# A decoder trunk's mixer loop, opened PSUM banks and first X tile: three edits in the order of TensorE's work

## The chip, the cores and the metric

The kernel runs on one core of one Trainium2 chip. The metric is the device time in microseconds of one execution, the median of three runs. One execution was also profiled, and every row below comes from that one.

## What is computed

Two layers of a decoder trunk on 256 tokens of width 1024, all in float32:

```python
for i in range(DEPTH):                       # DEPTH = 2
    mix = token_mixer(x, positions, w_in[i], w_attn_proj[i], w_ret_proj[i], ret_gn_g[i], ret_gn_b[i], w_out[i])
    x = layer_norm(DN_ALPHA * x + mix, ln1_g[i], ln1_b[i])
    ple = sigmoid(x @ w_ple_gate[i]) * (p[i] @ w_ple_proj[i])
    x = layer_norm(DN_ALPHA * x + conv_ffn(x, w_up[i], conv_w[i], conv_b[i], w_down[i]) + ple, ln2_g[i], ln2_b[i])
```

The token mixer projects x with one wide matrix. From the columns it makes a dilated windowed attention (three groups of queries, keys and values for 8 heads of 128) and a chunked retention with rotary positions (4 heads, values 512 wide, a group norm, a SiLU gate). Both results go through a projection of their own, are gated by sigmoids, added, and go through w_out. The feed-forward part has 2 x 2816 hidden columns, a causal convolution of width 3, a GELU gate and w_down.

## The kernel before

**Products.** A float32 product is made of three products of split operands: each operand is held as a rounded high part (`_hi`) and the rest (`_lo`), and `split_product` issues high x high, high x low and low x high into one PSUM accumulation. These are lines L1013 to L1015 of nearly every row.

**Chunks.** The weights are streamed in chunks of 1 MB (1024 x 256). A ring of three slots holds `raw`, `w_hi` and `w_lo`. SyncE's DMA queue loads a chunk when the slot's low part was made from the chunk three before it (`lo_ready`), ScalarE rounds it (`to_hi`, L358) once the chunk's last product on the old contents is done (`chunk_done`), VectorE subtracts (`to_lo`, L596), and TensorE runs 48 products of 256 columns on it (`transposed`, `by_token`). Each engine has its own program, written out by hand with semaphores; on every engine the order of the text is the order of the work.

**Stages of a layer.** First the mixer, `mixer(l, j)`, for four values of j (two attention heads and one retention head each). j = 0 is written out, j = 1 to 3 are a loop of the hardware (`Fori`), 15 chunks a pass. Then the merge (gates, projections and w_out; a loop of two passes between written-out parts, `gate`, `mixers`, `from_mid`), a layer norm, the per-layer embedding with its gate, and the MLP (`up`, `from_mid`; a loop of eight passes of 120 products), then the second layer norm.

**PSUM.** `bank[0..3]` take the products of the chunks in turn, `acc[0..3]` the attention's and the retention's small products, the transposes and the sums over w_out and w_down. Retention's two tiles of 128 tokens are in `bank[3]` and `acc[3]`.

**The end of a mixer pass on TensorE.** Behind the last chunk (c = 14) `transpose_prob(1)` turns the second head's probabilities: nine transposes (L1130) of 128 columns into `acc[0..2]`. ScalarE copies them to `probT` (`copy_probT(1)`, L413) as its pass's last work. In the next pass, behind chunk 0, TensorE's `finish` turns the retention's result, eight transposes (L1098) into `acc[2]` and `acc[3]`, and then forms attention's output from `probT` (12 products of float32 operands, L1103 and L1105). ScalarE's `finish` at c = 1 scales the retention's result (L381), copies the attention's (L387) and, once VectorE has multiplied by the gate (L702), makes `ret_hi` (L391); VectorE makes the low parts.

**Clears.** `clear` (L1053) multiplies a block of zeros into a bank of 512 columns with `start=True`, so that all later products can add. It runs on `acc[0..3]` ahead of the merge and ahead of the MLP, and on `bank[2]` at the head of each of the four calls of `mixers`: 12 times a layer.

**The start.** SyncE issues, in this order, the identity (64.5 KB), X's first tile, half of chunk 0, its other half, X's second tile, and chunks 1 and 2. TensorE waits for a tile of X, turns it (L1083), runs four products on zeros (`keep_clock`), waits for the second tile, turns it, and starts chunk 0.

Of the kernel before, what the change touches and what calls it, by code (L numbers as in the profile page):

```python
# [22 lines left out]
P = 128  # L23
# [68 lines left out]
def program(nc, x, xT, positions, w_in, w_attn_proj, w_ret_proj, w_out, w_up, w_down,  # L92
            w_ple_gate, ple_operands, ln_rows, feature_params, constants, out):
    ctx = ExitStack()
    with ctx:
# [90 lines left out]
        acc = [ctx.enter_context(nc.psum_tensor(f"acc{i}", [P, 512], F32)) for i in range(4)]  # L186

# [47 lines left out]
        def _(sp):  # L235
# [21 lines left out]
            def mixer_loads(l, g, j, c_from):  # L257
# [91 lines left out]
        def _(act):  # L349
# [26 lines left out]
            def finish(l, j, done):  # L376

                act.wait_ge(ret_yT_done, done)
                act.wait_ge(feat_in, 16 * DEPTH)
                for k in range(4):  # L380
                    ins = nc.scalar.activation(ret_t[:, k, :], acc[2 + k // 2][:, (k % 2) * SEQ:(k % 2 + 1) * SEQ],  # L381
                                               ACT.Identity, scale=feat[:, l, bass.ds(j * 4 + (PC_GG + k), 1)],
                                               bias=feat[:, l, bass.ds(j * 4 + (PC_GB + k), 1)])
                ins.then_inc(ret_affine, 1)
                for a in range(2):
                    act.wait_ge(pv_done, done * 2 - 1 + a)
                    nc.scalar.activation(attn_hi[:, bass.ds(j * 2 + a, 1), :],  # L387
                                         acc[a][:, 0:SEQ].rearrange("p (a b) -> p a b", a=1),
                                         ACT.Copy).then_inc(attn_hi_ready, 1)
                act.wait_ge(ret_gated, done)  # L390
                nc.scalar.activation(ret_hi[:, bass.ds(j * 4, 4), :], ret_t, ACT.Copy).then_inc(ret_hi_ready, 1)  # L391
# [5 lines left out]
            def mixer(l, j):  # L397
# [12 lines left out]
                def copy_probT(a):  # L410
                    act.wait_ge(probT_done, it2 + a + 1)
                    for i in range(NG):
                        ins = nc.scalar.activation(probT[:, a, i, :], acc[i][:, 0:384], ACT.Copy)  # L413
                    ins.then_inc(probT_copied, 1)

                first = isinstance(j, int)
                for c in range(C_MIX):
                    if not (first and c == 0):
                        to_hi(l, g, r, c + 2)
                    if c == 1 and not first:  # L420
                        finish(l, value(j - 1), it)
# [15 lines left out]
                    if c == 12:  # L437
                        copy_probT(0)
# [8 lines left out]
                copy_probT(1)  # L447
# [13 lines left out]
            for l in range(DEPTH):  # L461
# [12 lines left out]
                for c in range(5):  # L474
                    to_hi(l, g, r, c + 2)
                    if c == 1:
                        finish(l, NJ - 1, (l + 1) * NJ)
                        act.wait_ge(ret_lo_ready, (l + 1) * NJ)
                    if c < 2:
                        copy_out(g, c, c, sig[:, c, :], func=ACT.Sigmoid)  # L480
# [105 lines left out]
        def _(dve):  # L586
# [112 lines left out]
            def finish(j, done):  # L699

                dve.wait_ge(ret_affine, done + 1)
                nc.vector.tensor_tensor(ret_t, ret_t, silu, ALU.mult).then_inc(ret_gated, 1)  # L702
                for a in range(2):
# [5 lines left out]
                dve.wait_ge(ret_hi_ready, done + 1)  # L709
                nc.vector.tensor_tensor(ret_lo[:, bass.ds(j * 4, 4), :], ret_t,  # L710
                                        ret_hi[:, bass.ds(j * 4, 4), :].bitcast(F32),
                                        ALU.subtract).then_inc(ret_lo_ready, 1)

            def mixer(l, j):
# [52 lines left out]
                for c in range(C_MIX):  # L767
# [14 lines left out]
                    if c == 1 and not first:  # L782
                        finish(value(j - 1), it)
# [35 lines left out]
            for l in range(DEPTH):  # L819
# [21 lines left out]
                for c in range(5):  # L841
                    to_lo(l, g, c + 2)
                    if c == 1:
                        finish(NJ - 1, (l + 1) * NJ)
# [160 lines left out]
        def _(pe):  # L1005
# [14 lines left out]
            def transposed(l, g, c, b, src_hi, src_lo, k0=0, start=True, stop=True):  # L1020
# [3 lines left out]
                for m in range(2):  # L1024
                    for k in range(KT):
# [3 lines left out]
                                            start and k == 0, stop and k == KT - 1 and (start or m == 1))  # L1029
# [30 lines left out]
            def mid_tile(hi, lo, t, slot, part=None, parts=2):  # L1060

                for h in range(2):
                    for k in range(2):
# [4 lines left out]
                                            hi[:, o:o + 512], lo[:, o:o + 512], False, part is not None and k == 1)  # L1068
# [4 lines left out]
            def from_mid(l, g, c, n):  # L1073
# [4 lines left out]
                mid_tile(hi, lo, 0, 0)  # L1078
                mid_tile(hi, lo, 1, 0).then_inc(chunk_done, 1)
# [12 lines left out]
            def finish(done):  # L1092

                pe.wait_ge(ret_y_ready, done)
                pe.wait_ge(probT_copied, done * 2)
                for t in range(TT):
                    for k in range(4):
                        ins = nc.tensor.transpose(acc[2 + k // 2][:, (k % 2) * SEQ + t * P:(k % 2) * SEQ + (t + 1) * P],  # L1098
                                                  ret_y[:, t, k * P:(k + 1) * P], ident)
                ins.then_inc(ret_yT_done, 1)  # L1100
                for a in range(2):
# [7 lines left out]
            def mixer(l, j):  # L1109
# [15 lines left out]
                def transpose_prob(a):  # L1125
                    pe.wait_ge(prob_ready, it2 + a + 1)
                    for i in range(NG):

                        for o, src in enumerate((i * P, 384 + i * 256, 384 + i * 256 + P)):
                            ins = nc.tensor.transpose(acc[i][:, o * P:(o + 1) * P], prob[:, src:src + P], ident)  # L1130
                    ins.then_inc(probT_done, 1)

                for c in range(C_MIX):
                    b = c % 3
                    if first and c < 3:
                        if c:
                            continue
                        if l == 0:
# [3 lines left out]
                            token_half(l, 0, 0, 0, range(4))  # L1142
                            weights_ready(g, 0)
# [23 lines left out]
                    if c == 0:  # L1167
                        finish(it)
# [5 lines left out]
                    if c == 11:  # L1174
# [7 lines left out]
                        transpose_prob(0)  # L1182
# [13 lines left out]
                    if c == 14:  # L1196
                        transpose_prob(1)
# [5 lines left out]
            for t in range(TT):  # L1203
                pe.wait_ge(x_in[t], 16)
                for h in range(2):
                    transpose_half(0, t, h)
                if t == 0:
                    keep_clock(4)
            for l in range(DEPTH):
# [44 lines left out]
                finish((l + 1) * NJ)  # L1254
                gate(g, 1, 1, 0)
                pe.wait_ge(ret_lo_ready, (l + 1) * NJ)
                pe.wait_ge(attn_lo_ready, (l + 1) * 2 * NJ + 2)
                pe.wait_ge(ret_affine, (l + 1) * NJ + 1)
# [122 lines left out]
```

## Time and profile before

| | |
|---|---|
| median of three runs | 1559.73 us (1558.87 to 1561.86) |
| the profiled execution's own time | 1560.72 us |
| its span, first to last instruction | 1558.9 us |
| TensorE busy (PE) | 1534.0 us, 98% of the span |
| VectorE (DVE), ScalarE (ACT) busy | 919.5 us, 744.2 us |
| the core's DMA engines | 50.5% busy on the weight queue, mean 171 GB/s |
| mean granted TensorE clock | 0.998 |

The profile's clock starts with the first instruction, and all times of rows are microseconds on it. The profiled execution's time is 1.8 us more than its span. A matmul row shows a duration that includes its passage through the array, while the next one starts earlier: for the time that TensorE needs, the steps between starts are to be read, 0.12 us for a product of 256 columns. A release called "issue" is an engine's idle time for which no other engine and no transfer accounts.

### The profile page before, as it was taken

What the parts mean: (1) busy time and instruction counts of PE and PEld (TensorE: products, weight loads), DVE (VectorE), ACT (ScalarE), POOL (GpSimd) and SP (SyncE); (2) the same over time, 40 slices, a digit from 0 to 9 for tenths busy, and PEclk for the clock granted to TensorE, in tenths of its full rate; (3) what the DMA queues carried; (4) which work ended last, traced back from release to release, by engine and by line L of the source; (5) the groups of instructions that cost most, each with busy time, mean ns of one, the idle gap of its engine ahead of it and who ended that gap; (6) DMA issues with size and microseconds to landing.
All of it is one profiled execution on the core that took longest, in us unless ns stands there. A gap on an engine that the chain in (4) does not pass through costs nothing.

```text
span 1558.9 us, 27887 instructions
## 1 busy us (share of the span) xinstructions
PE 1534.0 (98%) x11770; PEld 1485.0 (95%) x11770; DVE 919.5 (59%) x1001; ACT 744.2 (48%) x783; POOL 22.9 (1%) x23
## 2 busy tenths in 40 slices
PE   8999999999999999999999999999999999999998
PEld 8999999999999989999999999999999999899997
DVE  5564553745644486666865646555465445776677
ACT  5454444444533345556534544534445333465553
POOL 0000000000000010000000000000000000100000
PEclk9999999999999999999999999999999999999999
DMA  8544535445446555556445454454453564655551
GB/s 289 180 137 164 185 110 189 136 154 172 147 155 212 177 199 178 197 181 216 162 162 166 160 163 162 135 178 137 148 169 129 181 211 162 216 189 176 181 198 65
DMA packets 231492, 266.09 MB, mean 171 GB/s; under 512 B 4192, under 2 KB 221792, under 8 KB 230880
## 3 DMA queue, kind: packets, MB, share of 16 engines
q1 hardware_dynamic: 231248, 264.44, 50.5%
q8 instruction: 86, 1.41, 0.4%
q10 hardware_dynamic: 144, 0.13, 0.1%
q14 instruction: 14, 0.11, 0.0%
HBM read 263.50 MB, written 1.05 MB: 170 GB/s over the span
## 4 chain that ended last, share of the span: by engine, by line
PE 93%; DVE 4%; issue 1%; ACT 1%; DMA 1%; SPq 0%; DVEq 0%
PE bank L1013 26%; PE bank L1014 26%; PE bank L1015 26%; PE acc L1013 3%; PE acc L1014 3%; PE acc L1015 3%; PE acc L1103 1%; PE acc L1121 1%; DVE w_lo L596 1%; PE acc L1130 1%; PE acc L1118 1%; PE acc L1105 1%; DVE stat L618 1%; DMA X<-x 1%; DVE X L641 0%
## 5 line engine op out<-in xcount | busy, mean ns | idle before, releaser
L596 DVE TENSOR_TENSOR w_lo<-raw,w_hi 128x2048 fp32r<-128x2048 f32 x241 | 551.6, 2291 | 446.9 <-ACT w_hi L358 446.6
L1013 PE MATMUL bank<-xT_hi,w_hi 128*128 128x256 f32 x2240 | 637.2, 284 | 0.0
L1015 PE MATMUL bank<-xT_hi,w_lo 128*128 128x256 f32 x2240 | 633.8, 283 | 0.0
L1014 PE MATMUL bank<-xT_lo,w_hi 128*128 128x256 f32 x2240 | 633.8, 283 | 0.0
L358 ACT ACTIVATE w_hi<-raw 128x2048 fp32r<-128x2048 f32 x243 | 463.9, 1911 | 156.3 <-PE bank L1015 98.0
L1013 PEld LDWEIGHTS bank<-xT_hi,w_hi 128*128 128x128 f32 x2240 | 429.8, 192 | 2.0 <-DVE w_lo L596 0.4
L1014 PEld LDWEIGHTS bank<-xT_lo,w_hi 128*128 128x128 f32 x2240 | 429.8, 192 | 1.6
L1015 PEld LDWEIGHTS bank<-xT_hi,w_lo 128*128 128x128 f32 x2240 | 429.8, 192 | 0.0
L1013 PE MATMUL bank<-w_hi,xT_hi 128*128 128x256 f32 x768 | 220.1, 287 | 10.4 <-issue 7.1
L1014 PE MATMUL bank<-w_lo,xT_hi 128*128 128x256 f32 x768 | 217.9, 284 | 0.0
L1015 PE MATMUL bank<-w_hi,xT_lo 128*128 128x256 f32 x768 | 217.9, 284 | 0.0
L366 ACT ACTIVATE scratch<-bank 128x512 f32<-128x512 f32 x112 | 66.9, 597 | 299.7 <-PE bank L1015 299.5
L1013 PEld LDWEIGHTS bank<-w_hi,xT_hi 128*128 128x128 f32 x768 | 147.9, 193 | 12.9 <-issue 12.5
L1015 PEld LDWEIGHTS bank<-w_hi,xT_lo 128*128 128x128 f32 x768 | 148.0, 193 | 0.0
L1014 PEld LDWEIGHTS bank<-w_lo,xT_hi 128*128 128x128 f32 x768 | 148.0, 193 | 0.0
L889 DVE SCALAR_TENSOR_TENSOR scratch<-scratch,feat 128x256 f32<-128x256 f32 x176 | 77.5, 482 | 59.6 <-ACT scratch L527 55.0
L1013 PE MATMUL acc<-w_hi,mid_hi 128*128 128x512 f32 x224 | 87.7, 392 | 0.3 <-DVE mid_lo L601 0.3
L1014 PE MATMUL acc<-w_lo,mid_hi 128*128 128x512 f32 x224 | 87.5, 390 | 0.0
L1015 PE MATMUL acc<-w_hi,mid_lo 128*128 128x512 f32 x224 | 87.2, 389 | 0.0
L395 ACT ACTIVATE mid_hi<-scratch 128x512 fp32r<-128x512 f32 x30 | 18.9, 631 | 112.1 <-DVE scratch L901 70.0
L1015 PE MATMUL bank<-ret,w_lo 128*128 128x256 f32 x256 | 72.4, 283 | 0.0
L1013 PE MATMUL bank<-ret,w_hi 128*128 128x256 f32 x256 | 72.4, 283 | 0.0
(156 smaller groups left out, 1452.6 us busy)
## 6 DMA issues: line engine op xcount, KB each, us to landing
raw<-w_in SPq DMA_DIRECT2D x135, 1024.0 KB, 5.0
raw<-w_up SPq DMA_DIRECT2D x44, 1024.0 KB, 5.0
raw<-w_down SPq DMA_DIRECT2D x20, 1024.0 KB, 5.0
raw<-w_ret_proj SPq DMA_DIRECT2D x16, 1024.0 KB, 5.1
raw<-w_attn_proj SPq DMA_DIRECT2D x8, 1024.0 KB, 5.1
raw<-w_out SPq DMA_DIRECT2D x8, 1024.0 KB, 5.0
raw<-w_ple_gate SPq DMA_DIRECT2D x8, 1024.0 KB, 5.1
scratch<-ln_rows SPq DMA_DIRECT2D x4, 1024.0 KB, 7.0
```

The costliest lines, as they stand in the source:

```text
L358: nc.scalar.activation(w_hi[:, s, :], raw[:, s, :], ACT.Copy).then_inc(hi_ready, 1)
L366: nc.scalar.activation(dst, src, func, scale=scale).then_inc(bank_read[b], 1)
L395: nc.scalar.activation(mid_hi[:, slot, :, :], mid, ACT.Copy).then_inc(mid_hi_ready, 1)
L596: nc.vector.tensor_tensor(w_lo[:, s, :], raw[:, s, :], w_hi[:, s, :].bitcast(F32), ALU.subtract).then_inc(lo_ready, 1)
L618: ins = nc.vector.bn_stats(st_ln[:, t, h * 6:(h + 1) * 6], Y[v])
L889: ins = nc.vector.scalar_tensor_tensor(out=conv[:, 2 * half + b, :], in0=hpad[:, 2 * half + b, tap:tap + SEQ], scalar=feat[:, l, bass.ds(i ...
L1013: mm(dst, st_hi, mv_hi, start=start, stop=False)
L1014: mm(dst, st_hi, mv_lo, start=False, stop=False)
L1015: return mm(dst, st_lo, mv_hi, start=False, stop=stop)
L1103: mm(acc[a][:, 0:SEQ], att_v[:, i, 0, a * P:(a + 1) * P], probT[:, a, i, 0:SEQ], start=(i == 0), stop=False)
L1105: ins = mm(acc[a][:, P:SEQ], att_v[:, i, 1, a * P:(a + 1) * P], probT[:, a, i, SEQ:384], start=False, stop=(i == NG - 1))
L1118: mm(acc[0][:, i * P:(i + 1) * P], qk[:, 2 * i, a, 0:P], qk[:, 2 * i + 1, a, 0:P], start=True, stop=True)
```

## The change

Three edits. In the mixer, TensorE's pass ends with its last chunk: the second head's transposes of probabilities move behind chunk 0 of the next pass (of the merge, for the last j), directly behind the retention's transposes, which now go to `bank[3]` and `acc[3]`; attention's output moves from behind chunk 0 to behind chunk 1. ScalarE and VectorE follow: `finish` is cut into `finish_ret` at c = 1, with the copies of `probT` in it, and `finish_attn` at c = 2. Second, `clear` is gone; the first product into a bank opens it, for which the merge's loop is written out on TensorE and the MLP's first pass is taken out of its loop. Third, SyncE issues X's first tile ahead of the identity and waits for it ahead of chunk 0's second half and of X's second tile, and TensorE turns the second tile after the first 12 products of chunk 0.

```diff
@@ SyncE
+            x_tile(0)
             sp.dma_start(const[:, CC_ID:NCC], constants[:, CC_ID:NCC]).then_inc(ident_in, 16)
-            x_tile(0)
             sp.dma_start(raw[:, 0, 0:CE // 2].rearrange("p (k n) -> p k n", k=4),
                          part(w_in, 0, 0, 4, RV0, CH)).then_inc(first_loaded, 16)
+            sp.wait_ge(x_in[0], 16)
             sp.dma_start(raw[:, 0, CE // 2:CE].rearrange("p (k n) -> p k n", k=4),
                          part(w_in, 0, 4, 4, RV0, CH)).then_inc(raw_loaded[0], 16)
             x_tile(1)
@@ ScalarE
+            def copy_probT(a, n):
+                act.wait_ge(probT_done, n)
+                for i in range(NG):
+                    ins = nc.scalar.activation(probT[:, a, i, :], acc[i][:, 0:384], ACT.Copy)
+                ins.then_inc(probT_copied, 1)
+
-            def finish(l, j, done):
+            def finish_ret(l, j, done):
...
                 for k in range(4):
-                    ins = nc.scalar.activation(ret_t[:, k, :], acc[2 + k // 2][:, (k % 2) * SEQ:(k % 2 + 1) * SEQ],
+                    ins = nc.scalar.activation(ret_t[:, k, :], ret_yT[k // 2][:, (k % 2) * SEQ:(k % 2 + 1) * SEQ],
...
                 ins.then_inc(ret_affine, 1)
+                copy_probT(1, done * 2)
+                act.wait_ge(ret_gated, done)
+                nc.scalar.activation(ret_hi[:, bass.ds(j * 4, 4), :], ret_t, ACT.Copy).then_inc(ret_hi_ready, 1)
+
+            def finish_attn(j, done):
+
                 for a in range(2):
                     act.wait_ge(pv_done, done * 2 - 1 + a)
...
                     if c == 1 and not first:
-                        finish(l, value(j - 1), it)
+                        finish_ret(l, value(j - 1), it)
+                    if c == 2 and not first:
+                        finish_attn(value(j - 1), it)
...
-                copy_probT(1)
@@ VectorE: finish is cut in the same way, at c = 1 and c = 2
@@ TensorE
-            def transposed(l, g, c, b, src_hi, src_lo, k0=0, start=True, stop=True):
+            def transposed(l, g, c, b, src_hi, src_lo, k0=0, start=(True, True), stop=True):
...
-                                            start and k == 0, stop and k == KT - 1 and (start or m == 1))
+                                            start[m] and k == 0, stop and k == KT - 1 and (start[1] or m == 1))
...
-            def clear(dst):
-                mm(dst, zero_r[:, 0:P], zero_r[:, :], start=True, stop=False)
...
+            def transpose_prob(n):
+                pe.wait_ge(prob_ready, n)
+                for i in range(NG):
+
+                    for o, src in enumerate((i * P, 384 + i * 256, 384 + i * 256 + P)):
+                        ins = nc.tensor.transpose(acc[i][:, o * P:(o + 1) * P], prob[:, src:src + P], ident)
+                ins.then_inc(probT_done, 1)
+
+            def transpose_ret(done):
                 pe.wait_ge(ret_y_ready, done)
-                pe.wait_ge(probT_copied, done * 2)
...
+            def attend(done):
+                pe.wait_ge(probT_copied, done * 2)
                 for a in range(2):
                     for i in range(NG):
...
                             token_half(l, 0, 0, 0, range(4))
+                            pe.wait_ge(x_in[1], 16)
+                            for h in range(2):
+                                transpose_half(0, 1, h)
                             weights_ready(g, 0)
...
                     if c == 0:
-                        finish(it)
+                        transpose_ret(it)
+                        transpose_prob(value(it * 2))
+                    if c == 1:
+                        attend(it)
...
-                    if c == 14:
-                        transpose_prob(1)
...
                 def mixers(g, c, j):
                     pe.wait_ge(bank_read[2], l * USES[2] + j + (U_MERGE[2] + 1))
-                    clear(bank[2][:, :])
-                    transposed(l, g, c, 2, ret_hi, ret_lo, 0, start=False, stop=False)
-                    transposed(l, g, c + 1, 2, ret_hi, ret_lo, KT, start=False)
+                    transposed(l, g, c, 2, ret_hi, ret_lo, 0, start=(True, False), stop=False)
+                    transposed(l, g, c + 1, 2, ret_hi, ret_lo, KT, start=(False, False))
                     pe.wait_ge(bank_read[3], l * USES[3] + j + (U_MERGE[3] + 1))
+                    if j == 0:
+                        pe.wait_ge(attn_lo_ready, (l + 1) * 2 * NJ + 2)
...
                 gate(g, 0, 0, 0)
-                finish((l + 1) * NJ)
+                transpose_ret((l + 1) * NJ)
+                transpose_prob((l + 1) * 2 * NJ)
                 gate(g, 1, 1, 0)
+                attend((l + 1) * NJ)
...
-                for a in range(4):
-                    clear(acc[a][:, :])
                 mixers(g, 2, 0)
-                with pe.Fori(0, NJ - 2) as j:
-                    g = pe.snap(L0 + C_MERGE + j * 6)
+                for j in range(NJ - 2):
+                    g = L0 + C_MERGE + j * 6
                     gate(g, 5, 0, j + 1)
-                    from_mid(l, g, 6, pe.snap(nm + j + 1))
+                    from_mid(l, g, 6, nm + j + 1, first=j == 0)
...
-                for a in range(4):
-                    clear(acc[a][:, :])
                 up(g, 0, 0, 0)
                 up(g, 1, 1, 0)
-                with pe.Fori(0, NF - 3) as i:
+                up(g, 2, 0, 1)
+                up(g, 3, 1, 1)
+                from_mid(l, g, 4, nm + 1, first=True)
+                with pe.Fori(1, NF - 3) as i:
```

## Rows read from the trace of the kernel before

**Rows 1.** The page: the chain of work that ended last, shares by engine.
```profile
PE 93%; DVE 4%; issue 1%; ACT 1%; DMA 1%; SPq 0%; DVEq 0%
```

**Rows 2.** The chain in order of time, among its longest pieces: start, length, what.
```profile
210.19 1.66 issue
...
312.51 2.03 issue
...
414.24 0.98 PE acc L1130 x9
...
431.53 0.92 PE acc L1053 x4
...
1082.73 1.96 issue
```

**Rows 3.** The same chain from 980 to 984 us.
```profile
980.56 1.49 issue
...
982.44 0.12 PE bank L1014
```

**Rows 4.** The same chain from 425 to 434 us.
```profile
425.13 0.43 PE acc L1103 x2
```

**Rows 5.** Stretches: length, PE, PEld, DVE, ACT, POOL busy (count), PEclk, DMA share, GB/s.
```profile
484.70:519.20 34.50, 34.50 (x267) 33.50 (x266) 16.46 (x11) 12.99 (x9) 0.00 (x0) 1.00 0.63 215
943.21:1045.37 102.16, 100.67 (x812) 99.33 (x812) 55.38 (x63) 47.18 (x53) 0.70 (x1) 1.00 0.47 156
1045.37:1149.49 104.12, 102.16 (x813) 100.83 (x812) 55.41 (x63) 47.20 (x53) 0.69 (x1) 0.98 0.46 153
1085.67:1089.09 3.42, 3.42 (x18) 3.42 (x18) 2.29 (x1) 0.15 (x1) 0.00 (x0) 0.50 0.16 52
```

**Rows 6.** DMA queues from 211.85 to 312.51 us, one mixer pass: packets, MB, share.
```profile
q8 instruction: 9, 0.15, 0.6%
```

**Rows 7.** DMA queues from 450.2 to 484.7 us, the merge loop's first pass.
```profile
q8 instruction: 2, 0.03, 0.4%
```

**Rows 8.** DMA queues from 484.7 to 519.2 us, its second pass; this is the only one.
```profile
q1 hardware_dynamic: 6452, 7.41, 62.7%
```

**Rows 9.** DMA share, 977.3 to 978.3 us in 40 slices of 0.025: one instruction packet.
```profile
DMA  0009000000000000000000000000000000000000
```

**Rows 10.** The same, 979.3 to 980.5 us in 40 slices of 0.03: the next one.
```profile
DMA  0000900000000000000000000000000000000000
```

**Rows 11.** ScalarE from 407 to 437 us in order of time: start, length, instruction.
```profile
415.25 1.26 ACT L413 ACTIVATE scratch<-acc 128x384 f32<-128x384 f32 x3 [0.38 <-PE acc L1130]
...
423.31 1.93 ACT L381 ACTIVATE scratch<-acc,feat 128x256 f32<-128x256 f32 x4
...
426.91 1.06 ACT L391 ACTIVATE ret<-scratch 128x1024 fp32r<-128x1024 f32 x1 [0.70 <-DVE scratch L702]
```

**Rows 12.** The start, all engines in order of time.
```profile
8.17 1.94 PE L1083 MATMUL acc<-const,X 128*128 128x128 f32 x8 [3.65 <-DMA X<-x]
...
11.73 1.23 DVE L689 TENSOR_TENSOR w_lo<-raw,w_hi 128x1024 fp32r<-128x1024 f32 x1 [0.26 <-ACT w_hi L454]
...
15.30 1.91 ACT L358 ACTIVATE w_hi<-raw 128x2048 fp32r<-128x2048 f32 x1 [0.51 <-DMA raw<-w_in]
```

**Rows 13.** VectorE from 0 to 45 us.
```profile
17.24 2.29 DVE L596 TENSOR_TENSOR w_lo<-raw,w_hi 128x2048 fp32r<-128x2048 f32 x1 [1.73 <-ACT w_hi L358]
```

**Rows 14.** The chain from 0 to 15 us, and SyncE's issue in it.
```profile
2.12 0.87 SPq L275
...
3.03 9.24 DMA X<-x
...
12.31 1.84 PE acc L1083 x8
```

**Rows 15.** Stretches at the start, columns as in group 5.
```profile
2.00:3.00 1.00, 1.00 (x3) 0.76 (x3) 0.00 (x0) 0.47 (x1) 0.00 (x0) 1.00 0.43 96
...
6.00:7.00 1.00, 0.00 (x0) 0.00 (x0) 0.00 (x0) 0.00 (x0) 0.00 (x0) 1.00 1.03 372
```

More of the change, by code:

```diff
@@ L186, in program @@
         acc = [ctx.enter_context(nc.psum_tensor(f"acc{i}", [P, 512], F32)) for i in range(4)]
+        ret_yT = (bank[3], acc[3])
         raw_loaded = [sem(f"raw_loaded{s}") for s in range(RING)]
@@ L408, in exp @@
                                          accum_out=row_sum[:, 1:2]).then_inc(exp_done, 1)
[L410 to L414, printed above, removed]
                 first = isinstance(j, int)
@@ L437, in mixer @@
                     if c == 12:
-                        copy_probT(0)
+                        copy_probT(0, it2 + 1)
                         act.wait_ge(decayed_ready, it + 1)
@@ L476, in _ @@
                     if c == 1:
-                        finish(l, NJ - 1, (l + 1) * NJ)
+                        finish_ret(l, NJ - 1, (l + 1) * NJ)
                         act.wait_ge(ret_lo_ready, (l + 1) * NJ)
+                    if c == 2:
+                        finish_attn(NJ - 1, (l + 1) * NJ)
                     if c < 2:
@@ L697, in _, with finish_ret, finish_attn @@
             angles()
-            def finish(j, done):
+            def finish_ret(j, done):
                 dve.wait_ge(ret_affine, done + 1)
                 nc.vector.tensor_tensor(ret_t, ret_t, silu, ALU.mult).then_inc(ret_gated, 1)
+                dve.wait_ge(ret_hi_ready, done + 1)
+                nc.vector.tensor_tensor(ret_lo[:, bass.ds(j * 4, 4), :], ret_t,
+                                        ret_hi[:, bass.ds(j * 4, 4), :].bitcast(F32),
+                                        ALU.subtract).then_inc(ret_lo_ready, 1)
+            def finish_attn(j, done):
                 for a in range(2):
@@ L708, in finish @@
                                             ALU.subtract).then_inc(attn_lo_ready, 1)
[L709 to L712, printed above, removed]
             def mixer(l, j):
@@ L782, in mixer @@
                     if c == 1 and not first:
-                        finish(value(j - 1), it)
+                        finish_ret(value(j - 1), it)
+                    if c == 2 and not first:
+                        finish_attn(value(j - 1), it)
                     if c in (0, 1):
@@ L843, in _ @@
                     if c == 1:
-                        finish(NJ - 1, (l + 1) * NJ)
+                        finish_ret(NJ - 1, (l + 1) * NJ)
+                    if c == 2:
+                        finish_attn(NJ - 1, (l + 1) * NJ)
                 merge(g, (3, 4), 0, nm + 1)
@@ L1058, in keep_clock, with mid_tile @@
                     mm(bank[0][:, :], zero_r[:, 0:P], zero_r[:, :], start=True, stop=True)
-            def mid_tile(hi, lo, t, slot, part=None, parts=2):
+            def mid_tile(hi, lo, t, slot, part=None, parts=2, first=False):
                 for h in range(2):
@@ L1067, in mid_tile @@
                                             mid_lo[:, slot, k, t * P:(t + 1) * P],
-                                            hi[:, o:o + 512], lo[:, o:o + 512], False, part is not None and k == 1)
+                                            hi[:, o:o + 512], lo[:, o:o + 512],
+                                            first and k == 0, part is not None and k == 1)
                     if part is not None and h < parts:
@@ L1071, in mid_tile, with from_mid @@
                 return ins
-            def from_mid(l, g, c, n):
+            def from_mid(l, g, c, n, first=False):
                 pe.wait_ge(mid_lo_ready, n)
@@ L1077, in from_mid @@
                 hi, lo = w_hi[:, slot(l, c), :], w_lo[:, slot(l, c), :]
-                mid_tile(hi, lo, 0, 0)
-                mid_tile(hi, lo, 1, 0).then_inc(chunk_done, 1)
+                mid_tile(hi, lo, 0, 0, first=first)
+                mid_tile(hi, lo, 1, 0, first=first).then_inc(chunk_done, 1)
             def transpose_half(m, t, h):
@@ L1123, in scores @@
                     ins.then_inc(scores_done, 1)
[L1125 to L1131, printed above, removed]
                 for c in range(C_MIX):
@@ L1181, in mixer @@
                         ins.then_inc(ret_scores_done, 1)
-                        transpose_prob(0)
+                        transpose_prob(it2 + 1)
                     if c == 12:
@@ L1202, in _ @@
             pe.wait_ge(ident_in, 16)
[L1203 to L1208, printed above, removed]
+            pe.wait_ge(x_in[0], 16)
+            for h in range(2):
+                transpose_half(0, 0, h)
+            keep_clock(4)
             for l in range(DEPTH):
```

8 lines of the change are left out of this document (2 added, 6 removed).

## The prediction

> **What bounds the kernel now.** I read the page's chain first: 93% of it is TensorE's own work [rows 1]. So the time is TensorE's instructions, one step after another, plus the few places where it stands still, and an edit pays if it takes a step or a standstill away. Next the chain in order of time. In it the reader is to see four pieces named "issue", of 1.66, 2.03, 1.49 and 1.96 us [rows 2, 3], 7.14 us together. Each stands behind nine transposes of L1130, where a pass of the mixer's loop ends and the next begins (j = 1 to 2 and 2 to 3, in both layers). At the loop's exit, behind the same nine transposes, there is none: the piece at 414.24 is followed by no wait. The same view shows four clears in a row at 0.92 us, 0.23 each. A product of 256 columns takes 0.12 us [rows 3].
>
> Then I looked at what TensorE fetches. A mixer pass is 812 matmuls with a weight load each, some 1,650 instructions with its waits and register steps [rows 5]; during one, 9 instruction packets of 16 KB arrive [rows 6]. The merge loop's first pass has 267 pairs and 2 packets [rows 5, 7], about 256 instructions a packet; its second pass has none, the weight queue stands alone [rows 8]. So a short loop is kept and the mixer's is fetched anew at each pass. Layer 1's first loop end shows it: a packet starts at 977.4 [rows 9], the next at 979.4, 2.0 us later [rows 10], where a block otherwise lasts 102.16 / 6.4 = 16 us, and TensorE runs dry from 980.56 to 982.05. The second packet is the loop's beginning, fetched when the branch asks for it. That is what "issue" is here: a fetch of about 3 us, of which the instructions queued behind the branch hide a part.
>
> The Trainium skill, "Runtime: NRT & Kernel Launch", section "Instruction fetch mechanics", says that a taken branch whose target is outside the current two-page window waits for a DMA. By that the merge loop, three blocks long, would stall too; it does not, so the window is wider here.
>
> One more cost hangs on these gaps. Behind the fourth the granted clock is 0.50 for 3.42 us [rows 5], its lower level of 1.2 GHz. That pass lasts 104.12 us against 102.16; 0.47 of the difference is the longer gap, 1.49 is the clock. TensorE had stood still for 1.96 us just before.
>
> **The change, part by part.**
>
> *Clears.* 12 a layer go, 24 in all, each on the path (products ahead and behind it without a wait) at 0.92 / 4 = 0.23 us [rows 2]: -5.5 us. The first product that opens a bank in their place was there before. Were the engines behind TensorE late at those places, the gain would be lost there; VectorE is busy 16.5 of 34.5 us in the merge [rows 5], so I keep it whole. Bounds: -5.5 and -4.5.
>
> *The moved transposes and products.* The same instructions run in another place, two changes of operand kind a pass as before: 0. The new wait is attention's on `copy_probT`, now behind chunk 1. Count from the end of chunk 0. ScalarE copies out chunk 0 (about 0.6, from 1.06 for twice the elements), rounds chunk 3 (1.91), scales (1.93), copies `probT` (1.26): ready at 5.7 [rows 11, 12]. TensorE turns 17 blocks (nine take 0.98, so 1.85) and runs 48 products (5.76): it asks at 7.6. Cover 1.9 us. Behind that wait stand chunk 2 and everything later on TensorE. In the merge, `mixers` waits for `ret_lo`: `ret_hi` adds 1.06 and VectorE's low part no more than 2.29, its time for twice the elements: 9.1 [rows 11, 13]; TensorE gets there after attention, at least 6 x 0.43 later [rows 4], so at 10.2 or after. Hidden too, but with 1.1 us.
>
> *The merge loop and the MLP's first pass written out.* No instruction on the path, since their branches show no gap. But the code grows, and that moves the blocks (below).
>
> *The start.* Today the first product starts at 12.31 + 1.84 = 14.15 [rows 14], chunk 0 ends 48 x 0.12 later, at 19.9, and chunk 1's low part is there at 17.24 + 2.29 = 19.53 [rows 13]. So no more than 0.4 us can be won unless chunk 1 comes earlier; ScalarE started on it as it landed, at 15.3 [rows 12]. In the new order it comes behind a wait: X's first tile (transposes at 8.17 today; I take 7.1, since it is issued first and shares with half as much, bounds 6.2 and 8.1), then two issues of 0.87 ahead of it [rows 14]. The queues have run empty by then and take about 2 us to fill, as in the first stretches (96 GB/s between 2 and 3 us, 372 between 6 and 7) [rows 15]. From 9.1, 2.1 MB at 0.37 MB/us take 5.7 us: 14.8 if chunk 2 does not share, 2.1 more if it shares as much as today. That is 0.5 earlier to 1.6 later; I take +0.6 us, bounds -0.4 and +2.
>
> *The loop's end.* Without transposes behind it, products of 0.12 stand in the queue in place of transposes of 0.11: at most 0.1 us more cover an end. That alone would leave the gaps. What may remove them is which blocks a pass touches. Its 1,650 instructions are 6.4 blocks; with 9 packets a pass it touches eight and fetches one ahead. The last packet starts 2.0 us before the loop's beginning is asked for, 17 products or 34 instructions: the pass ends at most that far inside its last block. Ahead of layer 1's loop the diff changes the code by, in instructions: written-out merge +524, MLP pass +243, ten clears -20, nine transposes out of each j = 0 and one set into the merge -18, waits about +2: +730, that is 2 x 256 + 218, or 38 back. 38 is more than 34, so the last boundary falls behind the branch: seven blocks and one ahead, eight. In layer 0 the shift is 18 back: inside the 34, and I take it that nothing changes there.
>
> Are eight kept? The trace bounds it: the merge's three blocks and one ahead are kept, nine are not. If the store is a power of two, it is 4 or 8. I take 8, at somewhat better than one in two. Then layer 1's two gaps go (-3.45), and the slow stretch of 1.49 behind one of them; in layer 0 only the 0.2.
>
> The same section of the skill gives TensorE 128 KiB of instruction memory in 16 KiB blocks. That would be eight, which supports the choice; no row here shows the number itself.
>
> **The sum**, against the profiled execution's 1560.72 us: -5.5 +0.6 -0.2 -3.45 -1.49 = 1550.7 us. The median of the runs is 1.0 us below the profiled one, which I put down to that slow stretch, as not all runs need have it; so nothing more is subtracted.
>
> **The rivals.**
>
> *The gaps stay in both layers* (a smaller store, or a boundary some instructions off): -5.5 +0.6 -0.4 = 1555.4 with the slow stretch, 1554.4 against the median. For it: every mixer pass in this trace is refetched, and the margin is 4 of 256 instructions by the bound. Against it: the same layout argument puts the true place well inside the 34, since the branch comes before its fetch.
>
> *They go in both layers.* Either layer 0's shift of 18 suffices too, or the wait ahead of the nine transposes kept the queue short and a full queue of products now hides the fetch. Another 1.66 + 2.03 - 0.2: 1547.2. For it: the first of these needs the boundary only a few instructions later than I think. Against it: the exit at 414.24 [rows 2] gives no sign of a short queue.
>
> *Slower:* ScalarE's copies make attention wait. It is one wait, met eight times (once for each j and layer). The gain of 10 us is used up when each lasts 1.25 us, that is when `probT` comes at 8.9 instead of 5.7; at 9.4, 1.75 us each, it would be 1550.7 + 14 = 1564.7. Against it: ScalarE is busy 47 of 102 us in a pass [rows 5].
>
> *The start's wait costs more*: SyncE's stall delays chunk 1 by the bound's 2 us and no more; with gaps unchanged 1555.8. It decides nothing.
>
> **How the numbers follow.** Gone in layer 1 alone 0.44, unchanged 0.33, gone in both 0.15, slow copies or another new wait 0.04, the start at its worst or clears half hidden 0.04. The likeliest gives 1550.7, with its own range of 1549 to 1552.5. The range for 8 in 10 reaches over both neighbours: 1547 to 1555.6. This kernel's measurement tells 0.2%, 3.1 us, from no change. All three main cases are beyond it: faster 0.93, same 0.05, slower 0.02.
>
> **What would show it.** No row L1053. In layer 1 no "issue" piece at the two loop ends, and 0 instruction packets in a whole third pass; in layer 0 two pieces of 1.5 to 2 us and 9 packets a pass. First product near 12, but chunk 1's at 20 to 21. No idle time of TensorE ahead of L1103's products. The prediction is wrong if layer 1's passes still fetch packets, if layer 0's stop, or if TensorE waits for `probT`, `ret_lo` or chunk 1's weights for over 1 us.

## The result, and the profile after

The kernel after takes 1544.99 us (median of 4 runs, 1544.81 to 1545.38), the kernel before on the same chip 1559.92 (4 runs): a ratio of 0.9903, 95% interval 0.9886 to 0.9920. It is 14.9 us faster. The prediction was 1550.7 with a range of 1547.0 to 1555.6: the sign was right, the gain was under-estimated by 5.7 us, and the time lies below the range.

The profiled execution took 1545.38 us, its span 1543.6 against 1558.9. From its page: busy time of the engines, the chain by engine, the instruction queue.

```profile
PE 1525.7 (99%) x11746; PEld 1478.3 (96%) x11746; DVE 919.1 (60%) x1001; ACT 743.5 (48%) x783; POOL 22.9 (1%) x23
...
q8 instruction: 56, 0.92, 0.3%
...
PE 93%; DVE 4%; DMA 1%; ACT 1%; issue 1%; SPq 0%; DVEq 0%
```

TensorE has 24 matmuls less, the clears, and the instruction queue moved 56 packets where the kernel before moved 86. Stretches of one mixer pass each, two in layer 0 and two in layer 1 (columns as in [rows 5]):

```profile
172.46:272.87 100.41, 100.41 (x813) 99.31 (x812) 55.32 (x63) 47.08 (x53) 0.70 (x1) 1.00 0.48 157
272.87:373.27 100.40, 100.40 (x812) 99.30 (x812) 55.31 (x63) 47.06 (x53) 0.69 (x1) 1.00 0.48 157
935.99:1036.39 100.40, 100.40 (x812) 99.30 (x812) 55.30 (x63) 47.10 (x53) 0.70 (x1) 1.00 0.48 157
1036.39:1136.80 100.41, 100.41 (x813) 99.31 (x812) 55.32 (x63) 47.09 (x53) 0.69 (x1) 1.00 0.48 156
```

Each contains a loop end, and in each TensorE is busy from end to end: 100.4 us where the two passes of [rows 5] took 102.16 and 104.12. In both layers, not only in layer 1, the "issue" pieces of [rows 2, 3] are gone, and the stretch at clock 0.50 with them. The DMA queues from 207 to 307 us, the counterpart of [rows 6], have a single row:

```profile
q1 hardware_dynamic: 15600, 15.73, 47.9%
```

No instruction packet comes in this pass; there were nine. All that TensorE still waits for on other engines and on transfers (what, total us, times, longest):

```profile
PE bank L1029 <- DVE w_lo L605: 2.3, 3, 0.8
PE acc L1097 <- DMA const<-constants: 1.8, 1, 1.8
PE bank L1029 <- POOL w_lo L995: 1.7, 2, 0.9
PE bank L1071 <- DVE stat L667: 1.6, 1, 1.6
PE bank L1029 <- DVE w_lo L698: 1.3, 1, 1.3
PE acc L1097 <- DVE X L650: 1.3, 1, 1.3
PE acc L1029 <- DVE mid_lo L610: 0.2, 1, 0.2
```

Nothing here is `probT` or `ret_lo`: the moved transposes and products brought no wait. The start, in the chain from 0 us:

```profile
0.75 5.16 DMA X<-x
...
5.92 0.38 SPq L277
...
6.35 0.51 SPq L256
...
6.90 8.02 DMA raw<-w_in
...
14.94 1.92 ACT w_hi L360
...
16.89 2.30 DVE w_lo L605
...
19.33 0.35 PE bank L1029
```

X's first tile lands at 5.91 us, the loads held back start then, chunk 1 is there at 14.92 and TensorE begins it at 19.33. (L277 issues the second half of chunk 0, L256 the second tile of X; L360 and L605 make the high and the low part.) In the kernel before its low part was ready at 19.53 [rows 13] and TensorE, still on chunk 0, began it at 19.91.

The accounts, for the two profiled executions (1560.72 - 1545.38 = 15.3 us): clears 24 x 0.23 = 5.5; four gaps, 1.66 + 2.03 + 1.49 + 1.96 = 7.1; the slow stretch 1.5; the start 0.6. Together 14.7. One thing is left out of this sum: a loop end with a gap costs more than the gap. The pass of 102.16 us in [rows 5] has a gap of 1.49 and the one of 104.12 has 1.96 and the slow stretch's 1.49; what is left is 100.67 both times, where a pass without a gap takes 100.40. With four times 0.27 the sum is 15.8, half a microsecond more than was measured.

### The profile page after: what moved, and what is told of

Its sections match the earlier page's. It is cut to its first block, busy times and chain, and to the rows that moved or that the text cites. A ratio compares the mean times of both kernels' runs of the same rounds, so it can differ in the third digit from the quotient of the medians.

```text
span 1543.6 us, 27813 instructions
## 1 busy us (share of the span) xinstructions
PE 1525.7 (99%) x11746; PEld 1478.3 (96%) x11746; DVE 919.1 (60%) x1001; ACT 743.5 (48%) x783; POOL 22.9 (1%) x23
## 4 chain that ended last, share of the span: by engine, by line
PE 93%; DVE 4%; DMA 1%; ACT 1%; issue 1%; SPq 0%; DVEq 0%
PE bank L1029 26%; PE bank L1030 26%; PE bank L1031 26%; PE acc L1029 3%; PE acc L1030 3%; PE acc L1031 3%; DVE w_lo L605 1%; PE acc L1126 1%; PE acc L1144 1%; PE acc L1111 1%; PE acc L1141 1%; PE acc L1128 1%; DVE stat L627 1%; DMA raw<-w_in 1%; ACT w_hi L360 0%
## 5 line engine op out<-in xcount | busy, mean ns | idle before, releaser
L605 DVE TENSOR_TENSOR w_lo<-raw,w_hi 128x2048 fp32r<-128x2048 f32 x241 | 551.6, 2291 | 449.7 <-ACT w_hi L360 449.4
L360 ACT ACTIVATE w_hi<-raw 128x2048 fp32r<-128x2048 f32 x243 | 463.8, 1910 | 158.0 <-PE bank L1031 98.6
```

Of the source, the lines that this page charges most:

```text
L360: nc.scalar.activation(w_hi[:, s, :], raw[:, s, :], ACT.Copy).then_inc(hi_ready, 1)
L605: nc.vector.tensor_tensor(w_lo[:, s, :], raw[:, s, :], w_hi[:, s, :].bitcast(F32), ALU.subtract).then_inc(lo_ready, 1)
```

## The experiments

The disputed question is why layer 0's gaps went too. Two theories:

- *Placement.* This theory supposes that TensorE's instructions are fetched in blocks of 256, one packet each, and that eight blocks are kept. A pass that touches seven blocks, with the one fetched ahead, would stay; a pass that touches eight would be fetched anew. What decides is where the loop lies, and any edit ahead of it moves it.
- *Queue.* In the kernel before, nine transposes behind a wait stand at the pass's end. Without them TensorE would have more products issued and waiting when the branch comes, and working them off would hide the fetch.

The count's zero is arbitrary; only differences matter. Layer 1's places are good to a few instructions only (see the boundary below). A small product on zeros at the start adds two instructions:

```diff
@@ TensorE, the kernel after, ahead of X's first transposes
+            for _ in range(N):
+                mm(bank[0][:, 0:64], zero_r[:, 0:P], zero_r[:, 0:64], start=True, stop=True)
```

with N = 18, 9, 5 and 65 for shifts of 36, 18, 10 and 130 ("36 on" in the table; "20 back" is a shift the other way). All kernels of this question, by the place of the end; "both" and "none" say at how many of a layer's two loop ends TensorE has a gap (each ratio is with the kernel before on the same chip, whose medians were 1558.7 to 1560.75):

| kernel | layer 0: place, gaps | layer 1: place, gaps | instruction packets | median us (ratio, interval) |
|---|---|---|---|---|
| before | 208, both | 211, both | 86 | 1559.92 |
| after | 190, none | 173, none | 56 | 1544.99 (0.9903, 0.9886 to 0.9920) |
| after, 36 on | 226, both | 209, both | 92 | 1555.75 (0.9974, 0.9964 to 0.9985) |
| after, 18 on | 208, both | 191, none | 74 | 1548.86 (0.9935, 0.9918 to 0.9951) |
| after, 10 on | 200, both | 183, none | 74 | 1551.07, one run |
| after, 130 on | 64, none | 47, both | 74 | 1573.27, one run |
| mixer edit alone | 190, none | 192, none | 50 | 1550.72 (0.9943, 0.9926 to 0.9961) |
| clears edit alone | 208, both | 192, none | 74 | 1549.17 (0.9935, 0.9917 to 0.9953) |
| start edit alone | 208, both | 211, both | 86 | 1559.94 (1.0002, 0.9993 to 1.0012) |
| before, 20 back | 188, none | 191, none | 50 | 1552.22 (0.9950, 0.9933 to 0.9967) |

The packets fit one rule: 50 for a kernel without gaps, 9 more for each pass that is fetched anew, 6 more where the merge and an MLP pass are written out (before: 50 + 36; after: 56; clears alone: 56 + 18).

**The kernel after, its code 36 on.**

> The changed kernel with 18 small products on zeros (64 columns, 36 instructions) put into TensorE's idle time at the start, which moves all later code by 36 instructions and adds no time to the path (TensorE stands still there for 1.8 us, they need about 1.1). Placement theory (a pass of the mixer loop is refetched when its branch lies behind its last block boundary): the loop ends, counted in the changed kernel at places 190 and 173 of their blocks of 256, come to 226 and 209, behind where the kernel before had them (208 and 211), so all four gaps of 1.5 to 2.0 us come back, 9 instruction packets a pass, +6.6 to +8.6 us: 1551.5 to 1554. Queue theory (nothing behind the last chunk is what closed the gaps): no gap comes back, 1545.

All four gaps are back, with the transposes still behind chunk 0. From its chain:

```profile
209.97 1.81 issue
313.92 1.44 issue
320.17 0.68 issue
...
979.53 1.54 issue
1081.73 1.68 issue
```

It is 10.8 us slower than the kernel after (1555.75 against 1544.99). The five pieces are 7.1 of it, and behind the first of them the granted clock is 0.50 for 3.4 us. But the products added are not free, against what was expected: the 18 took 3.68 us and not 1.1, and chunk 1 begins at 20.46 instead of 19.33. So 1.1 us belong to the start and the rest to the shift. The piece at 320.17, 4.8 us behind the second gap, has no explanation here.

**The three edits, each alone on the kernel before.** The mixer edit: `finish` cut in two, transposes behind chunk 0, attention behind chunk 1. The clears edit: `start` from the first product, the merge and an MLP pass written out. The start edit: SyncE's order and its wait, and the second tile's transposes.

> The kernel before with the moved transposes and products alone (finish cut in two on the three engines), clears kept (the four ahead of the merge stand behind the first call of mixers) and the start as before. Loop ends at places 190 and 192. Both theories: no gap at the loop ends, -7.1 us, and -1.5 for the slow clock: 1551 to 1553. If the moved copies made attention wait, TensorE would show idle time ahead of its products and it would come out above that.

> The kernel before with the clears alone taken out (first products open the banks, merge loop and the MLP's first pass written out); the nine transposes stay behind the last chunk. Placement theory: layer 0's loop keeps its place 208, so its two gaps (1.66 and 2.03) stay; layer 1's comes to 192, so its two gaps and the slow clock behind one of them go: -5.5 -3.45 -1.5 = 1549.5 to 1551. Queue theory: all four gaps stay in both layers, -5.5: 1554.4 (1555 with a slow stretch).

> The kernel before with the new start alone (X's first tile ahead of the identity and waited for, its second tile turned behind the first 12 products). Loop ends stay at places 208 and 211. Both theories: the four gaps stay; chunk 1's first product at 19.3 instead of 19.9, -0.6 us: 1559.3 (1558.5 to 1560.5 as the slow clock comes or not).

The clears edit alone is the telling one: it leaves the transposes at the pass's end, and its gaps stay in layer 0, whose end does not move, and go in layer 1, whose end moves to 192. Its chain:

```profile
209.66 1.56 issue
311.89 1.73 issue
```

The mixer edit alone takes all four away: by its ratio 0.57% or 8.9 us, and the gaps and the slow stretch are 7.1 + 1.5 = 8.6. So it is worth its shift of the code and little or nothing beside it. The start edit alone does nothing that can be measured; in its profile the gaps are 1.80, 1.70, 2.04 and 1.88 us long, and chunk 1 begins at 19.18, 0.7 us earlier than in the kernel before. Its interval would hide a gain of that size.

**The kernel before, its code 20 back.** The transposes remain the pass's last work; ten products on zeros at the start are taken out.

```diff
@@ TensorE, the kernel before
-            keep_clock(6)
...
-                if t == 0:
-                    keep_clock(4)
```

> The kernel before without its ten products on zeros at the start (keep_clock left out: they compute nothing that is used), which moves all later code of TensorE forward by 20 instructions and changes nothing else; the nine transposes stay behind the last chunk. The loops end at places 188 and 191 of their blocks instead of 208 and 211. Placement theory: all four gaps go, with the slow clock behind them, -7 to -8.5 us less what a cold clock costs at the start (up to 2): 1551 to 1553. Queue theory: all four gaps stay, 1558 to 1560.

No gap. The same nine transposes that stood ahead of the gap of 210.19 [rows 2] are now followed by a product at once (the chain from 209 to 213 us):

```profile
210.82 0.12 PE bank L1015
210.94 0.98 PE acc L1130 x9
211.93 0.12 PE bank L1013
212.05 0.12 PE bank L1014
```

and its second pass runs like the kernel after's:

```profile
209.82:310.23 100.41, 100.41 (x813) 99.31 (x812) 55.40 (x63) 47.15 (x52) 0.69 (x1) 1.00 0.47 157
```

It takes 1552.22 us, a ratio of 0.9950: about half of the change's gain, without the change. The shift itself is worth more than these 6.6 us, because leaving the ten products out costs something at the start: chunk 0's first 17 products then take 0.21 us each instead of 0.12, and the first products of L1121 come at 74.16 instead of 72.42 us, 1.7 later. The run refutes the queue theory: here the transposes are still the last work ahead of the branch and there is no gap, in the kernel shifted by 36 they are not and there is one.

**The kernel after, 18 and 10 on.** They look for the boundary.

> The changed kernel with 9 small products on zeros (18 instructions) in TensorE's idle time at the start: loops end at places 208 and 191. Placement theory: layer 0's two gaps come back (3.3 to 3.7 us), layer 1's do not: 1548 to 1550. Queue theory: no gap, 1545.

> The changed kernel with 5 small products on zeros (10 instructions): loops end at places 200 and 183. Both runs so far leave the boundary open between 192 (no gap) and 208 (gap). Placement theory: layer 1 without gaps, layer 0 with both or with none, which halves the interval. Queue theory: no gap.

At 208 and at 200 layer 0 has its gaps, while layer 1, at 191 and 183, has none. The kernels whose ends are at 192 have none either, so by this count a block begins at a place between 193 and 200. In the compiled stream of instructions layer 0's ends lie as in the table, but layer 1's 4 to 6 further on: 217 in the kernel before, 177 in the kernel after, 198 and 196 with the mixer and the clears edit alone, 197 in the kernel 20 back. No kernel changes sides by it. It would put the boundary at 199 or 200. The chain of the kernel 10 on, and the stretch behind its first gap:

```profile
208.43 2.27 issue
312.84 1.84 issue
```

```profile
211.40:214.80 3.40, 3.40 (x19) 3.40 (x18) 1.78 (x1) 0.00 (x0) 0.00 (x0) 0.50 0.51 164
```

Ten instructions that take 1 us at the start, where TensorE waits anyhow (chunk 1 begins at 18.92, no later than in the kernel after), put back 4.1 us of gaps and a stretch at 1.2 GHz. It is a single run.

**The kernel after, 130 on.** This one separates "touches eight blocks" from "ends a few instructions behind a boundary". Layer 0's loop now starts behind the boundary, at 208, and touches seven blocks though its end is more than 100 instructions into the last; layer 1's starts at 184, ahead of it, and touches eight.

> The kernel after with 65 small products on zeros (130 instructions) at TensorE's start; nothing is left out. Read for its gaps, not for its time, which the products at the start may lengthen by up to 4 us. Counting TensorE's instructions from the program's start in blocks of 256 whose boundaries lie at place 196 or so (from the runs so far: ends up to 193 without gaps, from 200 on with them), layer 0's mixer loop now starts behind a boundary (place 208) and touches 7 blocks, its end (place 64) 124 behind the last boundary; layer 1's starts ahead of a boundary (place 184) and touches 8, its end at place 47. Theory 'eight blocks fit, the loop's own and the one fetched ahead': no gap in layer 0, a gap of 1.4 to 2.3 us at both loop ends of layer 1, with 9 instruction packets for a pass. Rival 'only a block fetch still under way at the branch costs' (the end a few instructions behind a boundary): no gap in either layer. Rival 'a pass that ends anywhere behind its sixth boundary is refetched': the same for both layers, gaps in both or in neither.

Layer 0: none. Layer 1: both. One pass of layer 0 and the two of layer 1:

```profile
218.00:318.00 100.00, 100.00 (x810) 98.89 (x810) 54.98 (x62) 47.01 (x52) 0.69 (x1) 1.00 0.48 157
...
981.32:1089.90 108.58, 102.46 (x814) 101.07 (x813) 55.32 (x63) 47.10 (x52) 0.69 (x1) 0.97 0.45 146
1089.90:1198.86 108.96, 102.58 (x813) 101.19 (x812) 55.26 (x63) 47.09 (x52) 0.69 (x1) 0.97 0.44 146
```

```profile
983.52 1.88 issue
...
986.02 4.24 issue
```

Placement's count of blocks holds where the two rivals in the expectation fail. The size I had expected was wrong: these loop ends cost 8.2 and 8.6 us (108.58 and 108.96 against 100.40), since a second gap of 4.24 us follows the first by 0.6 (4.66 at the other loop end), and a stretch at the lower clock follows that. The loop starts only some 12 instructions ahead of its block's end; it may be that the first packet brings little to run and the next is waited for in full, but that is argued from this one kernel and not shown. The 65 products took 13.71 us, not the 4 I had allowed, 0.21 each. They put the transposes at 18.23 instead of 6.34, but chunk 1, whose load runs meanwhile, only 11.2 us later (30.50 instead of 19.33). Together 28.0 us, of the 27.9 between the two profiled executions (1573.27 and 1545.38).

**The start.** Three variants of SyncE's order, the loops' ends at 190 and 173 as in the kernel after.

```diff
@@ chunk 2's load waits for X's second tile
+                    sp.wait_ge(x_in[1], 16)
@@ no wait for X's first tile
-            sp.wait_ge(x_in[0], 16)
@@ the identity first
-            x_tile(0)
             sp.dma_start(const[:, CC_ID:NCC], constants[:, CC_ID:NCC]).then_inc(ident_in, 16)
+            x_tile(0)
```

> The changed kernel with SyncE waiting for X's second tile ahead of chunk 2's load. In the changed kernel chunk 1's low part comes 0.8 us late for TensorE, because its transfer shares the queues with chunk 2's. If sharing is what makes it late, it lands up to 1 us earlier and chunk 1 starts at 18.4 to 18.9 instead of 19.3: 1544.2 to 1544.7. If the queue's wait for X's first tile makes it late, nothing changes, 1545.0, or chunk 2 comes late in its turn.

> The kernel after without SyncE's wait for X's first tile: the first tile is still loaded alone and first, the other X rows and the loads behind them are issued straight after it. Places of the loops unchanged, so no gaps. Theory 'the wait costs the start of chunk 1 what the queues stand empty': chunk 1's first product moves from 19.3 us to about 18.8 while X's first tile lands at about 6.5 rather than 5.9, time 1544.3 to 1545.0 (the kernel after: 1545.0). Rival 'the wait is what the start's gain comes from': X's first tile lands with the others, at 8 us or later, first product after 12 us, chunk 1's first product no earlier than 19.9, time 1545.4 to 1546.2.

> The kernel after with the identity's load issued ahead of X's first tile. Places of the loops unchanged, so no gaps. Theory 'TensorE waits last for the identity at 6.34 us, 0.43 us behind X's tile': the transposes start at 5.9 to 6.3 us, and the rest of the start moves by at most 0.4 us, time 1544.6 to 1545.2. Rival 'chunk 1's gate loads set the start, not chunk 0': no change beyond 0.2 us.

Chunk 2 later: 1545.40 us (1544.50 to 1546.18), without the wait: 1545.36 (1545.30 to 1545.49), against 1544.99; both the same as the kernel after within 0.2%, and chunk 1 begins at 20.11 and 19.29. Whether chunk 2's load is what makes chunk 1 late stays open: the profiled execution of that variant had the lower clock in chunk 0 (below), and chunk 1's rounding waited for X's second tile and not for its load. Without the wait neither theory's times came: the queues stay full (379 GB/s from 6 to 8 us, where the kernel after has 208), the transposes start at 6.85 instead of 6.34, and chunk 1 begins 0.04 us earlier. The wait neither costs nor earns anything that can be measured: the queues stand partly empty for it, and the transposes start half a microsecond earlier.

The identity first: 1546.48 (1545.83 to 1547.45). That is 1.1 us slower than the variant without the wait, measured on the same chip, and the two ranges do not overlap. In its profile:

```profile
1.18 6.28 DMA X<-x
...
7.60 1.37 PE acc L1097 x8
```

```profile
10.00:12.00 2.00, 0.72 (x3) 0.09 (x1) 1.54 (x2) 0.92 (x2) 0.00 (x0) 0.50 1.03 375
12.00:15.00 3.00, 3.00 (x14) 3.00 (x15) 1.23 (x1) 0.68 (x1) 0.00 (x0) 0.50 1.06 368
```

X's tile lands at 7.46 and not at 5.91, TensorE stands still for 3.07 us ahead of its transposes instead of 1.82, and behind that its clock is at the lower level up to about 15 us, so chunk 1 begins at 20.84. Neither theory had this: 0.43 us of waiting for 64 KB was not worth sending it first. That the longer standstill brought the lower clock is not shown. It also came in the variant with chunk 2 later, behind 2.14 us of standstill, and with the start edit alone, behind 1.79 us and then 2.10; in the kernel after it did not, behind 1.82 and 1.28:

```profile
10.00:15.00 5.00, 4.21 (x21) 4.24 (x21) 1.87 (x2) 1.48 (x2) 0.00 (x0) 0.51 1.05 358
11.70:15.00 3.30, 3.30 (x18) 3.30 (x17) 1.95 (x3) 1.40 (x3) 0.00 (x0) 0.50 1.09 358
```

## Why the prediction was wrong, by its own steps

**The clears, -5.5:** right as far as it can be told. By the prediction's terms the clears edit alone, with layer 1's gaps (3.45) and the slow stretch, comes to 1560.7 - 5.5 - 3.45 - 1.5 = 1550.3 against the profiled time; its profiled execution took 1549.1. Of the rest 0.4 is in layer 0's gaps, which were shorter in it, and 0.5 in the two loop ends at 0.27.

**The moved transposes and products, 0:** right. No wait for `probT` or `ret_lo` on TensorE in either layer.

**Layer 1's gaps and the slow stretch, -3.45 and -1.49:** right in cause, and in size but for 0.27 at each loop end. The shift of 38 back is the difference of the places, 211 to 173 (40 in the compiled stream), and the ends at 192 show that 19 would have been enough.

**Layer 0's gaps, "inside the 34, and I take it that nothing changes there": this step failed**, and it carries most of the miss. Layer 0's two gaps went, and the prediction names that among its own signs of being wrong. The step left 1.66 + 2.03 - 0.2 = 3.5 us in the sum. Against the profiled execution the sum is 5.3 too high: 3.5 from here, 1.2 from the start and 1.1 from the four times 0.27, which it did not have; these are 0.5 more than the miss. Without this step's error the time would still have come out 2.2 us above the measured median. The 34 instructions were an upper bound, the time between two packets (977.4 to 979.4, [rows 9, 10]) read as products at 0.12 us. It could show that 38 is enough; it could not show that 18 is too little. The runs put the boundary at 193 to 200, so the kernel before ended 8 to 15 instructions behind it in layer 0, and 11 to 18 in layer 1. Further on, against its first rival, the prediction itself says that the true place is "well inside the 34"; carried over to layer 0 that would have made "gone in both" at least as likely as "in layer 1 alone". It had 0.15.

**The rival "they go in both layers"** gave 1547.2 and is what happened to the gaps; its time is 2.2 us above the measured one. Of its two mechanisms the first is right (layer 0's shift suffices), the second, the queue, is refuted by the kernel before set 20 back.

**The rival "gaps stay in both"** is the kernel after 36 on, made on purpose: 1555.75, where the prediction gave 1555.4. That they are so close is partly luck, since 1.1 us of it are the products added at the start.

**The start, +0.6:** wrong in sign, by 1.2 us, and 0.2 below its lower bound of -0.4. The prediction took one time, 7.1, for X's tile and for its transposes (bounds 6.2 and 8.1). The tile landed at 5.91, and that is what SyncE's wait needed; the transposes waited for the identity until 6.34. Chunk 1 landed at 14.92, near the bound of 14.8 for a chunk 2 that does not share; but that bound was reckoned from a tile at 7.1, and from 5.91 it would be 13.6, so part of the lateness expected did come. Chunk 1 began at 19.33 where the prediction looked for 20 to 21. Alone the start edit shows no effect (1.0002, 0.9993 to 1.0012), in line with 0.6 us or less.

**Eight blocks in the store**, taken at "somewhat better than one in two": the passes behave so in all the kernels of the table, so it was the right choice. The boundaries at which they change, 256 apart, are not seen directly. The rule of the Trainium skill ("Runtime: NRT & Kernel Launch", "Instruction fetch mechanics") that a branch outside a two-page window waits for a DMA is contradicted by the same runs: a pass of seven blocks jumps back without a packet. The eight blocks that follow from the 128 KiB and 16 KiB of the same section agree with them.

## What to carry to other kernels

When a gap called "issue" stands at a loop's end and instruction packets come in every pass, the length of the loop in blocks and its place decide, not the work at its end; here 10 to 36 instructions more or fewer ahead of the loops were worth 4 to 10 us. Compare two versions of such a kernel at the same place, or count the instructions ahead of the loop and say for each on which side of a boundary it lies: at least 8.6 of the 15.3 us here are such a shift, and an edit could have been credited with them, or blamed, for no reason of its own. And a bound read from a trace is good in one direction only: where it proves one case, it is silent on the other.

## What the runs showed of the hardware that was not expected

- The cost of a refetched loop seems to depend on where the loop starts: 1.4 to 2.3 us of gap a pass at the 18 loop ends of six kernels, 6.1 and 6.4 us and a slow stretch in the one kernel whose loop starts some 12 instructions ahead of a boundary.
- TensorE's clock fell to 1.2 GHz for about 3.4 us behind some of the gaps (1.80, 1.81, 1.96, 2.04 and 2.27 us) and not behind others as long (2.03 in the kernel before, 1.84 in the kernel 10 on). The runs of kernels with four gaps spread over 3 to 4.5 us (the kernel 36 on: 1553.79 to 1558.34, the start edit alone: 1558.30 to 1561.91), those of the kernel after over 0.6; that these are such stretches coming and going is likely, but only argued.
- A product of 64 columns on zeros, with its weight load, took 0.21 us at the start, where one of 256 columns takes 0.12 us later on. As filler such products cost more than had been allowed. Whether they do so at full pace is open: the rows of the first 20 us say 1.00 for the granted clock even where TensorE runs at about half its pace. In the kernel 20 back, with chunk 0's products at 0.21 us each until 17.9, the row is

```profile
15.00:18.00 3.00, 3.00 (x16) 3.00 (x16) 1.41 (x2) 1.91 (x1) 0.00 (x0) 1.00 1.03 339
```
